# Transposing DMAs in place of TensorE transposes in a hybrid decoder block

## The edit

Every transpose that TensorE made in the three stages becomes a transposing DMA issued by SyncE. In the front it goes from the token-major tile in SBUF to the transposed buffer in SBUF; ScalarE's copies out of PSUM fall away, the normalised tiles get four buffers instead of two, and the projections rotate over eight PSUM banks instead of four. The output of differential attention is stored token-major, chunk by chunk, and transposed when the merge loads it; its slots in the score ring, its PSUM space and VectorE's copy are gone. In the sparse projection queries and keys are transposed by DMA; the keys go to a buffer from which ScalarE copies them to their places, and the last addition of the keys' rotation moves from VectorE to GpSimd. The first two loads of the sparse projection's input are issued during attention, and the first weight load one step earlier.

```diff
-    xs = [cv.t(BF16, D) for _ in range(2)]
+    xs = [cv.t(BF16, D) for _ in range(4)]
...
-    yan = [cf.t(BF16, 2, 128) for _ in range(8)]
-    yst = [cf.t(BF16, 1024) for _ in range(2)]
+    yan = [cf.t(BF16, 2, 128) for _ in range(4)]
...
+        h.dma_start(out=W[:, 0], in_=c.wdq_d[0]).then_inc(w_ld[0], 16)
         rs(0)
-        h.dma_start(out=W[:, 0], in_=c.wdq_d[0]).then_inc(w_ld[0], 16)
         rs(1)
...
-            t = tt - 4
-            if t % 4 == 3:
-                g = t // 4
-                h.wait_ge(xgc_a, t + 1)
+            if t % 4 == 0 and g >= 2:
+                h.wait_ge(xTn_st[g % 2], 16 * (g // 2))
+                h.wait_ge(pj_pe, 20 if t == 8 else 24 if t == 12 else 12 * (g - 1))
+            h.dma_start_transpose(out=xg[g % 2][:, :, (t % 4) * 128:(t % 4 + 1) * 128], in_=xs[t % 4]).then_inc(xtr_d[t % 4], 16)
+
+        tile(0)
+        tile(1)
+        for n in range(-2, nu + 4):
+            for t in tile_at.get(n, []):
+                tile(t)
+            if n in xstore_at:
+                g = xstore_at[n]
+                for i in range(4):
+                    h.wait_ge(xtr_d[i], 16 * (g + 1))
                 h.dma_start(out=c.xTn_s[g], in_=xg[g % 2]).then_inc(xTn_st[g % 2], 16)
+            if n - 2 in rope_at:
+                r = rope_at[n - 2]
+                t, i = ropes[r]
+                h.wait_ge(add_p, r + 1)
+                h.dma_start_transpose(out=qkT_all[:, :, i, t * 128:(t + 1) * 128], in_=tok[r % 4]).then_inc(qtr_d[r % 4], 16)
         h.wait_ge(xs_v, NT)
         h.dma_start(out=c.gffn_b[:], in_=c.ffn_g_d.partition_broadcast(128)).then_inc(gff_ld, 16)
         h.wait_ge(xTn_st[0], 16 * (NG // 2))
         h.wait_ge(xTn_st[1], 16 * (NG // 2))
-        for y in range(nk // 4 - 1):
-            h.wait_ge(yc_v, y + 1)
-            store_ya(h, y)
+        h.wait_ge(ex_a, 1)
+        for g in range(2):
+            nsa_x(c, h, g)
+        for n in range(nslots):
+            for k in store_at.get(n, []):
+                hd, ch = head_ch[k]
+                h.wait_ge(yan_v, 2 * (k + 1))
+                h.dma_start(out=c.ya_s[256 * ch:256 * ch + 256, 128 * hd:128 * hd + 128].rearrange("(q p) e -> p q e", p=128),
+                            in_=yan[k % 4]).then_inc(ya_st[k % 4], 16)
...
-        def xtr(t):
-            b = t % 2
-            h.wait_ge(xs_v, t + 1)
-            wait_pos(h, xgc_a, t - 1)
-            for k in range(8):
-                ins = h.transpose(bkb(b)[:, k * 128:(k + 1) * 128], xs[b][:, k * 128:(k + 1) * 128], c.ident_bf[:])
-            ins.then_inc(xtr_pe, 1)
-
-        xtr(0)
-        xtr(1)
-        for n in range(nu + 5):
-            for t in tr_at.get(n, []):
-                xtr(t)
-            if n - 4 in rope_at:
-                r = rope_at[n - 4]
-                h.wait_ge(add_p, r + 1)
-                wait_pos(h, qc_a, r - 1)
-                for hd in range(4):
-                    ins = h.transpose(bkb(4 + r % 2)[:, hd * 128:(hd + 1) * 128], tok[r % 4][:, 128 * hd:128 * hd + 128], c.ident_bf[:])
-                ins.then_inc(qt_pe, 1)
-            if n >= nu:
-                continue
+        for n in range(nu):
             t, i = units[n]
             if n % 8 == 0 and n < 24:
                 h.wait_ge(w_ld[i], 16)
-            h.wait_ge(xgc_a, t + 1)
-            if n >= 4:
-                if n - 4 in rope_at:
-                    h.wait_ge(rope_v, 3 * (rope_at[n - 4] + 1))
+            h.wait_ge(xtr_d[t % 4], 16 * (t // 4 + 1))
+            if n >= 8:
+                if n - 8 in rope_at:
+                    h.wait_ge(rope_v, 3 * (rope_at[n - 8] + 1))
                 else:
-                    h.wait_ge(dvc_a, units[n - 4][0] + 1)
+                    h.wait_ge(dvc_a, units[n - 8][0] + 1)
             for k in range(8):
-                ins = h.matmul(bk(ring[n % 4]), xg[(t // 4) % 2][:, k, (t % 4) * 128:(t % 4 + 1) * 128], W[:, i, k, :],
+                ins = h.matmul(bk(n % 8), xg[(t // 4) % 2][:, k, (t % 4) * 128:(t % 4 + 1) * 128], W[:, i, k, :],
...
+                    h.wait_ge(ex_a, x - 2)
+                    seen = x - 2
...
-        def xcopy(t):
-            g = t // 4
-            if t % 4 == 0 and g >= 2:
-                h.wait_ge(xTn_st[g % 2], 16 * (g // 2))
-                h.wait_ge(pj_pe, 20 if t == 8 else 24 if t == 12 else 12 * (g - 1))
-            h.wait_ge(xtr_pe, t + 1)
-            h.copy(out=xg[g % 2][:, :, (t % 4) * 128:(t % 4 + 1) * 128], in_=bkb(t % 2)[:, 0:1024].rearrange("p (a b) -> p a b", a=8)).then_inc(xgc_a, 1)
...
-            if n - 5 in rope_at:
-                r = rope_at[n - 5]
-                t, i = ropes[r]
-                h.copy(out=qkT_all[:, :, i, t * 128:(t + 1) * 128],
-                       in_=bkb(4 + r % 2)[:, 0:512].rearrange("p (a b) -> p a b", a=4))._wait_ge(qt_pe, r + 1).then_inc(qc_a, 1)
+                       in_=bk((n - 2) % 8).rearrange("p (a b) -> p a b", a=4))._wait_ge(pj_pe, n - 1).then_inc(dvc_a, 1)
...
-                    if k >= 8:
-                        h.wait_ge(ytr_pe, (k - 8) // 4 + 1)
+                    wait_pos(h, ya_st[k % 4], 16 * (k // 4))
                     for qs in range(2):
-                        h.scalar_tensor_tensor(out=yan[k % 8][:, qs, :], in0=ya[b][:, qs, :], scalar=sst[b][:, 4 + qs:5 + qs], in1=c.g08[:],
+                        h.scalar_tensor_tensor(out=yan[k % 4][:, qs, :], in0=ya[b][:, qs, :], scalar=sst[b][:, 4 + qs:5 + qs], in1=c.g08[:],
...
+def nsa_x(c, h, g):
+
+    h.dma_start(out=c.nxg[g % 2], in_=c.xTn_s[g]).then_inc(c.nxg_ld[g % 2], 16)
...
-            wait_pos(h, tr_pe, 2 * (t - 2) + 1)
+            wait_pos(h, nq_tr[b], 16 * (t // 2))
             h.tensor_tensor(out=nq_tok[b].rearrange("p (j g x) -> p g j x", j=4, g=2), in0=qa[b].rearrange("p (g j x) -> p g j x", g=2, j=4),
                             in1=qb[b].rearrange("p (g j x) -> p g j x", g=2, j=4), op=ALU.add).then_inc(nq_p, 1)
+            h.wait_ge(kr_v, 3 * (t + 1))
+            wait_pos(h, k_trd[b], 16 * (t // 2))
+            h.tensor_tensor(out=k_tok[b][:, 0:3, :].rearrange("p a b -> p (a b)"), in0=ka[b], in1=kb[b], op=ALU.add).then_inc(k_p, 1)
 
     def sync(h):
-        for g in range(2):
-            h.dma_start(out=xg[g], in_=c.xTn_s[g]).then_inc(xg_ld[g], 16)
-        h.wait_ge(c.dyc_v, ny)
-        c.store_ya(h, ny - 1)
-        for g in range(1, NG + 1):
-            if 1 < g < NG:
-                wait_pos(h, pj_pe, 12 * (g - 1))
-                h.dma_start(out=xg[g % 2], in_=c.xTn_s[g]).then_inc(xg_ld[g % 2], 16)
-            if g >= 1:
-                h.wait_ge(nqc_a, 4 * g)
-                h.dma_start(out=c.nq_s[g - 1], in_=nqs[(g - 1) % 2]).then_inc(nq_st[(g - 1) % 2], 16)
+        for i in range(4):
+            h.wait_ge(c.dya_st[i], 4 * c.n_chunk)
+        for t in range(NT + 1):
+            if t < NT:
+                g, b = t // 4, t % 2
+                if t % 4 == 0 and g >= 2:
+                    h.wait_ge(nq_st[g % 2], 16 * (g // 2))
+                h.wait_ge(nq_p, t + 1)
+                h.dma_start_transpose(out=nqs[g % 2][:, :, (t % 4) * 128:(t % 4 + 1) * 128], in_=nq_tok[b]).then_inc(nq_tr[b], 16)
+                h.wait_ge(k_p, t + 1)
+                h.wait_ge(v_a, 3 * t + 1)
+                wait_pos(h, kc_a, 5 * (t - 1))
+                h.dma_start_transpose(out=k_tr[b], in_=k_tok[b].rearrange("p a b -> p (a b)")).then_inc(k_trd[b], 16)
+                if t % 4 == 3 and g + 2 < NG:
+                    h.wait_ge(pj_pe, 12 * (g + 1))
+                    nsa_x(c, h, g + 2)
+            if t >= 4 and t % 4 == 0:
+                for i in range(2):
+                    h.wait_ge(nq_tr[i], 32 * (t // 4))
+                h.dma_start(out=c.nq_s[t // 4 - 1], in_=nqs[(t // 4 - 1) % 2]).then_inc(nq_st[(t // 4 - 1) % 2], 16)
         h.wait_ge(nq_st[0], 16 * (NG // 2))
         h.wait_ge(nq_st[1], 16 * (NG // 2))
-        h.wait_ge(c.dya_st[0], 64 * ((ny + 1) // 2))
-        h.wait_ge(c.dya_st[1], 64 * (ny // 2))
+        h.wait_ge(kc_a, 5 * NT)
...
-                        h.wait_ge((nr_v, kr_v, v_a)[bi], (3 * (t - 1), 4 * (t - 2) + 3, 3 * (t - 1))[bi])
+                        h.wait_ge((nr_v, kr_v, v_a)[bi], (3 * (t - 1), 3 * (t - 1), 3 * (t - 1))[bi])
                     for k in range(8):
                         ins = h.matmul(bk(3 * b + bi)[:, 0:cn], xg[g % 2][:, k, (t % 4) * 128:(t % 4 + 1) * 128], Wn[:, k, c0:c0 + cn],
                                        start=k == 0, stop=k == 7, skip_group_check=True)
                     ins.then_inc(pj_pe, 1)
-            t = tt - 2
-            if 0 <= t:
-                b = t % 2
-                h.wait_ge(nq_p, t + 1)
-                wait_pos(h, nqc_a, t)
-                for i in range(4):
-                    ins = h.transpose(bkb(6)[:, i * 128:(i + 1) * 128], nq_tok[b][:, i * 128:(i + 1) * 128], c.ident_bf[:])
-                ins.then_inc(tr_pe, 1)
-                h.wait_ge(kr_v, 4 * (t + 1))
-                h.wait_ge(v_a, 3 * t + 1)
```

(89 more changed lines are left out.)

52 lines of the change are left out of this document (21 added, 31 removed).

## The program it belongs to

```python
def hybrid_mixer(u, ...):                       # u = rms_norm(x, attn_norm_g)
    dq, dk, dv, nq, kc_, vc_, ks_, vs_, kw_, vw_, ngate, mgate = split(u @ w_in)
    dq, dk = apply_rope(dq), apply_rope(dk)
    # causal attention: softmax of map 0 minus lam * softmax of map 1, times v
    y_a = differential_attention(dq, dk, dv, lam)
    y_a = rms_norm(y_a, diff_subln_g) * (1.0 - lam_init)
    y_a = y_a.reshape(B, S, A_WIDTH) @ w_branch_a
    nq = apply_rope(nq)
    k_cmp = compress(apply_rope(kc_), ...); v_cmp = compress(vc_, ...)
    k_sel, k_win = apply_rope(ks_), apply_rope(kw_)
    o_c, o_s, o_w = nsa_attention(nq, k_cmp, v_cmp, k_sel, vs_, k_win, vw_)
    g = sigmoid(ngate)
    y_b = (g[:, :, 0] * o_c + g[:, :, 1] * o_s + g[:, :, 2] * o_w) @ w_branch_b
    mg = sigmoid(mgate)
    return (mg[:, :, 0] * y_a + mg[:, :, 1] * y_b) @ w_out

def reference(x, ...):
    h = x + hybrid_mixer(rms_norm(x, attn_norm_g), ...)
    u = rms_norm(h, ffn_norm_g)
    h = h + (silu(u @ w_gate) * (u @ w_up)) @ w_down
    return rms_norm(h, final_norm_g)
```

## Where the time went without the edit

| what | value |
|---|---|
| median of three runs | 2967.55 us |
| lowest and highest | 2919.05 and 3003.06 us |
| the profiled execution's own time | 2914.77 us |
| its span on the slowest core | 2913.3 us |
| TensorE busy | 2746.6 us (94%) |
| ScalarE busy | 1615.9 us (55%) |
| VectorE busy | 1322.2 us (45%) |
| GpSimd busy | 621.3 us (21%) |
| front | about 28 to 236 us |
| differential attention | about 236 to 740 us |
| sparse projection | about 740 to 900 us |

### Profiler output for the unedited kernel

How to read it: one execution, slowest core, us unless ns; L and a number is a source line. 1 busy time by engine, 2 the same in 40 slices (tenths; PEclk the granted TensorE clock), 3 DMA queues, 4 the chain that set the end, 5 groups by cost and what they waited for, 6 DMA issues and landing times.

```text
span 2913.3 us, 62092 instructions; the slowest of 8 cores (2899.9 to 2913.3 us)
## 1 busy us (share of the span) xinstructions
PE 2746.6 (94%) x23262; PEld 1519.9 (52%) x23262; DVE 1322.2 (45%) x3433; ACT 1615.9 (55%) x2098; POOL 621.3 (21%) x966
## 2 busy tenths in 40 slices
PE   6999998998998899999999999989999999999997
PEld 3555666666556555555555555544444444444443
DVE  5664444444884776655454533243222223222222
ACT  4558999999566757677878898931011010010110
POOL 5562111111222643333322221000000000000000
PEclk9999999999998999999999999999999999999998
DMA  7423434221221533534422222258345354354341
GB/s 167 147 95 67 77 67 73 44 53 43 78 88 48 129 138 111 171 112 137 124 86 99 81 84 99 84 170 279 129 139 166 117 173 153 130 181 136 140 158 53
DMA packets 126916, 336.63 MB, mean 116 GB/s; under 512 B 49089, under 2 KB 59586, under 8 KB 122178
## 3 DMA queue, kind: packets, MB, share of 16 engines
q1 hardware_dynamic: 113266, 276.70, 28.7%
q0 software_dynamic: 13360, 55.94, 9.7%
HBM read 304.64 MB, written 82.31 MB: 133 GB/s over the span
## 4 chain that ended last, share of the span: by engine, by line
PE 75%; ACT 8%; DVE 7%; issue 7%; DMA 1%; POOL 0%; SPq 0%; DVEq 0%; ACTq 0%; POOLq 0%
PE pair L1866 20%; PE pair L1878 10%; ACT arena L579 7%; PE pair L1564 7%; PE pair L1604 7%; PE pair L1586 5%; PE pair L458 5%; PE pair L844 5%; PE pair L1614 3%; PE pair L1631 3%; PE pair L520 2%; PE pair L488 2%; PE pair L1559 2%; ACT arena L1654 1%; PE pair L1555 1%
## 5 line engine op out<-in xcount | busy, mean ns | idle before, releaser
L1654 ACT ACTIVATE arena<-pair 128x1024 bf16<-128x1024 f32 (+2 forms) x744 | 733.9, 1005 | 185.5 <-PE pair L1564 105.0
L1866 PE MATMUL pair<-arena 128*128 128x512 bf16 x2816 | 611.1, 380 | 3.1 <-DMA arena<-wgu_s 3.1
L1885 ACT ACTIVATE arena<-pair 128x512 f32<-128x512 f32 x176 | 105.1, 597 | 788.2 <-PE pair L1866 788.2
L579 ACT ACTIVATE arena<-pair 128x1024 bf16<-128x1024 f32 (+1 forms) x544 | 488.7, 1110 | 12.1 <-PE pair L488 11.9
L1866 PEld LDWEIGHTS pair<-arena 128*128 128x128 bf16 x2816 | 275.7, 98 | 337.2 <-issue 6.5
L1586 PEld LDWEIGHTS pair<-arena 128*128 128x128 bf16 x5808 | 274.0, 98 | 165.1 <-issue 46.4
L1900 DVE TENSOR_TENSOR arena<-arena,pair 128x512 bf16<-128x512 f32 x176 | 121.1, 688 | 462.4 <-ACT arena L1885 462.4
L1586 PE MATMUL pair<-arena 128*128 128x65 bf16 (+1 forms) x5808 | 305.6, 195 | 25.9 <-DVE arena L1688 16.7
L1564 PE MATMUL pair<-arena 128*128 128x512 bf16 (+3 forms) x1152 | 318.7, 363 | 1.8 <-ACT arena L1654 1.5
L1878 PE MATMUL pair<-arena 128*128 128x512 bf16 x1408 | 305.2, 379 | 0.0
L520 PE MATMUL pair<-arena 128*128 128x129 bf16 x4224 | 291.9, 220 | 9.5 <-DVE arena L670 5.5
(11 more groups left out here) (182 smaller groups left out, 2882.6 us busy)
## 6 DMA issues: line engine op xcount, KB each, us to landing
arena<-wgu_s SPq DMA_DIRECT2D x176, 512.0 KB, 3.7
arena<-wm_s SPq DMA_DIRECT2D x64, 768.0 KB, 4.6
arena<-x SPq DMA_DIRECT2D x64, 512.0 KB, 4.6
arena<-xTn_s SPq DMA_DIRECT2D x16, 1024.0 KB, 5.9
h_s<-arena SPq DMA_DIRECT2D x32, 512.0 KB, 3.1
arena<-h_s SPq DMA_DIRECT2D x32, 512.0 KB, 4.4
y<-arena POOLq DMA_DIRECT2D x32, 512.0 KB, 3.1
wgu_s<-w_gu POOLq DMA_DIRECT2D x22, 512.0 KB, 5.7
```

The source lines that it names most:

```text
L579: h.activation(out=pbuf[n % NP].rearrange("p (s q) -> p s q", s=2)[:, :, 0:w], in_=src.rearrange("p (s q) -> p s q", s=2)[:, :, 0:w], func ...
L1654: h.activation(out=dst, in_=src, func=AF.Exp, scale=0.125)._wait_ge(qk_pe, s["e"] + 1).then_inc(ex_a, 1)
L1866: ins = h.matmul(bk(4 + 2 * (j % 2) + i), wr[J % 4][:, i, k, :], hT[G % 2][:, k, :], start=k == 0, stop=k == 7, skip_group_check=True)
```

## A guess before measuring

TensorE bounds the front and sparse projection, ScalarE the differential stage; DMA engines then limit the front. Front -7, differential -8, sparse -6, edges +12 sum to -9 us; from 2967.55 us, about 2958 us, range 2900 to 3035.

## Timing with the edit

Run time went down by 0.85%.

The changed kernel takes 2891.78 us (median of four runs, 2891.32 to 2892.31). Side by side the ratio to the kernel before is 0.9915, with an interval of 0.9891 to 0.9939: it is faster by 0.85%, some 25 us. Some executions in this study are disturbed and longer, 2967.55 and 3003.06 us of the kernel before among them; the undisturbed ones of before lie at 2912 to 2919 us, and that is what 2891.78 us compares with.

The account below looks back on a forecast made before the run.

Parts of the forecast that it names:

- The starting point: Whole kernel: the time before was taken as 2967.55 us, and the summed change of -9 us gave about 2958 us.
- Attention: Differential stage: ScalarE's exponentials wait only 12.1 us, the most that removed output transposes can return; counted as -8 us.
- The sparse projection: TensorE busy 157 of 160 us; 12 us possible, but a two-tile loop with 5.6 us transposes leaves -6 us.
- The edges: First tile, between front and attention, and before compression: latency that nothing hides, together about +12 us.
- The front: Front: DMA engines, 197 us together, replace TensorE as the limit; 5 to 10 of 35 us kept, counted as -7 us.

## Review

### Why the prediction was wrong

The forecast was 2958 us with a range from 2900 us, made of -7 us in the front, -8 us in attention, -6 us in the sparse projection and +12 us at the stages' edges. Measured were 2891.78 us and a ratio of 0.9915, -25 us. The main cause of the gain: TensorE lost work in the sparse projection, which it bounds (-16.4 us, 165.1 to 148.7 us), and the ring of score buffers in attention lost 15 turns without scores, which ScalarE, the bound there, had missed (-14.4 us, 503.2 to 488.8 us), while the front, which lost the most TensorE work, gave back nothing (+3.7 us). The steps that failed are the starting point of the subtraction and all four terms of the sum. The differences above hold the stages' edges. With the edges taken out, as the forecast sorted them, the front measured +3.1 us (forecast -7), attention -14.4 us (-8), the sparse projection -13.4 us (-6), the edges -2.4 us (+12) and what lies behind +1.7 us (nothing).

**The starting point.** The forecast subtracted from the median of 2967.55 us although the profiled execution, on which every row rests, took 2914.77 us. The two do not belong together: 53 of the 66 us between forecast and measurement are this step. The forecast's own sum of -9 us from 2914.77 us is 2906 us. The low end of 2900 us left room for a gain of 15 us from there, and the gain was 25 us: the sum, too, was short, by 16 us.

**Attention: the term was mis-sized.** The prediction took the 12.1 us that ScalarE waited as the most that could come back and counted 8. It was 14.4 us. After every fourth chunk of output the transposes took one of the turns of the ring of three score buffers. In such a turn no scores are made, and ScalarE, which takes one block of scores each 904 ns, misses one: 15 distances of 1.8 us in the mean are 13.5 us more than 15 usual ones. With 15 empty turns put back and nothing in them, attention took 498.0 us; with 8 unread transposes in each of them, 502.8 us, the old length. So 9 us were the turn itself (0.6 us each) and 5 us TensorE's time in it; VectorE's copy, which neither of these two kernels had, cost nothing that shows (502.8 us without it, 503.2 us with it). ScalarE's idle time understates this because neighbouring exponentials overlap in the records (a mean of 1.1 us each at a distance of 0.9 us), and a missed turn eats the overlap before it shows as idle time.

**The sparse projection: mis-sized.** The prediction saw that TensorE bounded the stage with 157 of 160 us busy, and then gave the gain away to a loop over two tiles (transpose, ScalarE's copies, next transpose) that it timed with the 5.6 us of the large transposing loads from HBM. The rows of the changed kernel say what such a transpose of 128 KB takes here:

```profile
L752 SPq DMA_TRANSPOSE arena<-arena x32: 1188/1190/1892, 746.2 to 875.6; - x32
...
DMA to landing us min/median/max: 2.4/2.5/5.4
```

These rows are of core 4. With 2.5 us the loop is shorter than two tiles, and no wait of TensorE's projection matmuls for it shows in the trace. With 8 unread transposes per tile given back to TensorE and all else unchanged, the stage grew by 14.1 us: 14 of the 16.4 us were the transposes' own time. Moving the keys' addition to GpSimd was worth nothing: with it back on VectorE the stage took 148.8 us.

**The edges: wrong sign.** +12 us were counted for latency that nothing hides, at the first tile, ahead of attention and ahead of the compression. From the last projection to the first scores it is 1.5 us more than before (4.2 for 2.7 us), but the front's first projection starts 1 us earlier, and the step into the compression is 2.9 us shorter (7.9 for 10.8 us). What shortened that step was not tested. The latency that did appear at the start lies a little later, within the front: with front and edges taken together, the forecast was +5 us and the measurement +0.7 us.

**The front: a small number by the wrong mechanism.** The prediction let the DMA engines' throughput replace TensorE as the limit: 197 us of DMA work in 208 us, with 7 of some 35 us of TensorE time kept. The share did rise to 0.88, and the front became 3.1 us longer, but not for that reason: with three quarters of the query and key bytes left out the share behind 100 us fell from 0.86 to 0.64 and attention started at the same 234.8 us. Two other things ate the front's gain of TensorE time. A "unit" is here one projection of one tile, 8 matmuls, 96 in all.

First, the pace behind the start. TensorE needs 5.18 us for the three units of a tile. From unit 24 on, of the 23 tiles in the changed kernel 6 to 14 took that time (six cores), 4 to 8 took 6.03 us, and a few took more, up to 10.5 us once on three of the cores, where VectorE computed the angles of the rotation in between; together that is 13 to 15 us more than TensorE needs. The turns of 6.03 us are a loop of VectorE and GpSimd. Rows of the timeline, one turn of it, core 4 (start, duration, engine, line, operation, in brackets the wait before):

```profile
189.43 1.27 POOL L323 TENSOR_TENSOR arena<-arena 128x512 bf16<-128x512 f32 x1 [2.55 <-DVE arena L566]
190.79 0.19 POOL L303 TENSOR_SCALAR arena<-arena 128x1 f32<-128x1 f32 x1
191.13 0.55 POOL L305 TENSOR_TENSOR arena<-arena,mhalf 128x1 f32<-128x1 f32 x1
191.64 1.26 POOL L323 TENSOR_TENSOR arena<-arena 128x512 bf16<-128x512 f32 x1
191.85 2.14 DVE L529 SCALAR_TENSOR_TENSOR arena<-arena,gffn_b 128x1024 bf16<-128x1024 f32 x1 [1.36 <-POOL arena L305]
193.91 0.68 DVE L562 TENSOR_TENSOR arena<-pair,arena 128x512 f32<-128x512 f32 x1
...
194.84 0.41 DVE L566 TENSOR_TENSOR arena<-pair,arena 128x256 f32<-128x256 f32 x1
...
195.46 1.28 POOL L323 TENSOR_TENSOR arena<-arena 128x512 bf16<-128x512 f32 x1 [2.55 <-DVE arena L566]
```

GpSimd's addition for one tile stands ahead of its two norm operations for another; VectorE's norm waits for those, VectorE's rotation stands behind the norm, and GpSimd's next addition waits for the rotation. No transpose is in that loop. With the norm's small operations moved one unit earlier, units 24 to 95 took 123.1 us instead of 135.9, TensorE's time for them (71 at 1.73 us), at a DMA share of 0.96: the order of these operations set the pace, and the DMA engines could serve the full one.

Second, the start. Unit 4 starts at 46.8 us instead of 36.4 and unit 24 at 93.3 instead of 80.2 us. Now the first matmuls of each tile wait for a DMA that is issued behind 512 KB loads at a time when the engines are full, and the granted clock is lower: on each core it stood at 0.50 (1.2 GHz) for 7 to 10 us between 33 and 47 us, from within the wait for unit 2 on, and on core 4 again from 54 to 61 us, around the end of a wait of 6.9 us. In the kernel before it was 1.00 up to 60 us. The stretch from 20 to 60 us on core 2, before and after; the last three numbers are clock (1.00 is 2.4 GHz), DMA share and GB/s:

```profile
20.00:60.00 40.00, 33.53 (x212) 18.00 (x212) 28.72 (x52) 17.94 (x28) 23.48 (x23) 1.00 0.88 211
```

```profile
20.00:60.00 40.00, 24.86 (x96) 9.74 (x97) 23.51 (x38) 7.82 (x15) 17.47 (x20) 0.91 1.08 230
```

What holds the start is not the first weight load alone: with that put back to its old place unit 2 came at 29.9 us, but unit 3 at 41.5 us, unit 4 at 44.9 us and attention at 234.2 us. It is only in small part the transposed bytes: with a quarter of them unit 4 came at 43.9 us, and the small transposes still took 9.2 us to land (median, core 2, first 60 us). What the traces point to is the second weight load, 1 MB, that GpSimd issues at 26 to 28 us. Core 2: the x transpose ahead of it, the weight load, the x transpose behind it, for which unit 2 waits:

```profile
L378 SPq DMA_TRANSPOSE arena<-arena x1: 1238/1238/1238, 22.4 to 22.4; - x1
...
DMA to landing us min/median/max: 5.6/5.6/5.6
...
L314 POOL DMA_DIRECT2D arena<-w_dqkv x1: 607/607/607, 26.2 to 26.2; - x1
...
DMA to landing us min/median/max: 10.1/10.1/10.1
...
L378 SPq DMA_TRANSPOSE arena<-arena x1: 3425/3425/3425, 28.8 to 28.8; - x1
...
DMA to landing us min/median/max: 9.3/9.3/9.3
```

On all eight cores the transpose behind the weight load took 8.9 to 11.1 us and landed 1.7 to 2.7 us after it, where the one ahead took 4.7 to 5.6 us. It was so in every kernel of this study that transposes x by DMA: with the first weight load put back it is the transpose of tile 3 or 4, with a quarter of the bytes it is tile 2 again. TensorE's transposes, before, needed no DMA at that point. No run moved the second weight load, so it is the likely cause and not a shown one. The place of the first weight load acts in the same way, and that is shown: with only that load put back behind GpSimd's first small operations, the second x tile, issued at 3 us, landed at 10.2 us instead of 18.3 us (core 2). What it costs depends on the rest. With TensorE's transposes put back in the front and the load left early, the front was 10.5 us longer than in the kernel before, which has the same transposes. So with the load early the transposing DMAs gain 6.8 us in the front, and with the load late they lose 3.1 us. The Trainium skill, "DMA: Bandwidth & Descriptors", section "Issuing engines are not separate DMA queues", says that DMAs of different engines interleave on the same 16 DMA engines; the trace agrees, as a GpSimd load issued at 2.49 us instead of 10.35 us moved a SyncE load's landing from 12.7 to 17.1 us.

### What to carry to other kernels

Ask stage by stage whether the work that leaves an engine is in the loop that sets the stage's pace: here the same step was worth 14 us where TensorE was without gaps, and nothing where a VectorE and GpSimd loop and late transfers stood right behind it. In a ring that feeds a saturated engine, count the turns without output: here each cost that engine 0.6 us when empty and 0.9 us, one distance of its starts, with the transposes in it, and the idle time showed only about two thirds of that. Before a step that waited for an engine is made to wait for a DMA, look at what else is in flight when it is issued. Subtract from the time of the profiled execution when repeated times scatter.

### What the runs showed of the hardware

A transposing DMA of 128x512 bf16 within SBUF landed in 2.5 us (median, sparse projection), one of 128x1024 in 4.8 us in the front behind 100 us (core 2). SyncE was busy 1.19 us issuing the first and 1.23 to 1.25 us the second: the cost of an issue hardly depended on the width. The load of 512x512 from HBM, four times as many rows, took 5.8 us to issue.

A weight load of 1 MB that GpSimd issued at 2.5 us instead of 9.1 us, with nothing else changed, moved the landing of a 512 KB load that SyncE issued at 3.0 us from 10.2 to 18.3 us (core 2).

VectorE's norm of 128x1024 took 1.28 us alone and 2.14 us where a GpSimd addition began 0.21 us before it (the loop above). The Trainium skill, "SBUF — State Buffer", section "SBUF: two separate sides", says that a VectorE operation with two SBUF inputs contends with a GpSimd operation that reads SBUF, and that the later one waits until the earlier one ends; the added 0.86 us is of that kind, if shorter than the 1.05 us that were left of the addition.
